# Second products of an expert block moved into the next block's first products, on one core of a Trainium2

### Which function is being tuned?

```python
def clamped_swiglu(hgu):
    gate, up = jnp.split(hgu, 2, axis=-1)
    gate = jnp.minimum(gate, SWIGLU_LIMIT)
    up = jnp.clip(up, -SWIGLU_LIMIT, SWIGLU_LIMIT)
    return gate * jax.nn.sigmoid(SWIGLU_ALPHA * gate) * (up + 1)

def routed_moe(h, w_router, b_router, w1, b1, w2, b2):
    ...
    def expert_block(args):
        xb, e = args
        return clamped_swiglu(xb @ w1[e] + b1[e]) @ w2[e] + b2[e]

    yb = lax.map(expert_block, (xs, block_exp)).reshape(P, D)
    y = jnp.zeros((T, D), h.dtype).at[row_tok].add(yb * row_gate[:, None].astype(yb.dtype))
```

### Which lines change?

Block i-1's turn of the activation now stands after chunk 2 of block i's first products, and its second products after chunk 3, ahead of the gather; the turn of the gathered rows stands after chunk 5. Blocks 0 and the last keep their second products outside. The one counter of used chunks is split into one for chunks 0 to 7 and one for chunks 8 to 11, so SyncE's order of loads is the same. ScalarE scales the next block's columns into `xt` piece by piece as the pieces are used. VectorE lays the bias of a half (gate, then up) as soon as it has clipped that half, and TensorE waits for the up half's bias only at its first up product.

```diff
+            def wait_for_place(sp, last, c):
+                if c < 8:
+                    sp.wait_ge(first_used, last * 8 + (c + 1))
+                else:
+                    sp.wait_ge(second_used, last * 4 + (c - 7))
...
                         for c in range(12):
-                            sp.wait_ge(used, last * 12 + (c + 1))
+                            wait_for_place(sp, last, c)
                             load_expert_chunk(sp, e, c)
...
-                    def copy_turned(i):
+                    def copy_turned(i, previous=None):
                         act.wait_ge(loop["gather_turned"], i + 1)
...
                         for k in range(KT):
+                            if previous is not None:
+                                act.wait_ge(first_used, previous * 8 + (k + 1))
                             nc.scalar.activation(xt[:, k % 4, k // 4, :], ...
...
-                    with act.Fori(1, n) as i:
+                    with act.Fori(2, n) as i:
+                        copy_activation(i - 1)
                         copy_gathered(i + 1)
+                        copy_turned(i + 1, i)
                         sigmoid(i)
-                        copies(i)
+                    copy_activation(n - 1)
...
-                        pe.wait_ge(loop["bias_used"], i + 1)
+                        pe.wait_ge(loop["gate_bias_laid"], i + 1)
...
                             for half in range(2):
+                                if c == 0 and half == 1:
+                                    pe.wait_ge(loop["bias_used"], i + 1)
...
-                            ins.then_inc(used, 1)
+                            ins.then_inc(first_used, 1)
...
-                    def products_and_gather(i, load):
-                        def gather_between(c):
+                    def products_and_gather(i, load, load_before=None):
+                        def between(c):
+                            if load_before is not None and c == 2:
+                                turn_activation(i - 1)
                             if c == 3:
+                                if load_before is not None:
+                                    second_products(i - 1, load_before)
                                 gather_next(i)
+                            if c == 5:
+                                turn_gathered(i + 1)
...
                     with pe.Fori(3, n) as i:
+                        load_before = pe.value_load(plan[0:1, bass.ds(i - 1, 1)], min_val=0, max_val=E - 1)
                         load = pe.value_load(plan[0:1, bass.ds(i, 1)], min_val=0, max_val=E - 1)
-                        products_and_gather(i, load)
+                        products_and_gather(i, load, load_before)
                         scatter_last(i)
-                        second_products(i, load)
+                    load = pe.value_load(plan[0:1, bass.ds(n - 1, 1)], min_val=0, max_val=E - 1)
+                    turn_activation(n - 1)
+                    second_products(n - 1, load)
...
-                    def activation(i):
+                    def activation(i, load=None):
                         dve.wait_ge(loop["gate_summed"], i + 1)
                         nc.vector.tensor_scalar(gate_, PS[:, 4, :], 7.0, None, ALU.min).then_inc(loop["gate_clipped"], 1)
-                        dve.wait_ge(used, i * 12 + 8)
+                        dve.wait_ge(loop["gate_clipped"], i + 1)
+                        if load is not None:
+                            dve.wait_ge(bias_landed, load * 16 + 16)
+                            pass_on()
+                            lay_bias(range(2))
+                        dve.wait_ge(first_used, i * 8 + 8)
                         nc.vector.tensor_scalar(up, PS[:, 5, :], 7.0, -7.0, ALU.min, ALU.max).then_inc(steps, 1)
-                        dve.wait_ge(loop["gate_clipped"], i + 1)
+                        if load is not None:
+                            dve.wait_ge(steps, i * 8 + 5)
+                            pass_on()
+                            lay_bias(range(2, 4))
...
                     with dve.Fori(1, n) as i:
-                        activation(i)
-                        gates_of_slots(i, load_of(i + 1))
-                        lay_bias()
+                        activation(i, load_of(i + 1))
+                        gates_of_slots(i)
```

More of the change, by code:

```diff
@@ L2814, in routed_experts @@
             count = ranks[:, 0, :]
-            used = ctx.enter_context(nc.semaphore("expert_chunk_used"))
+            first_used = ctx.enter_context(nc.semaphore("expert_first_chunk_used"))
+            second_used = ctx.enter_context(nc.semaphore("expert_second_chunk_used"))
             steps = ctx.enter_context(nc.semaphore("block_steps"))
@@ L2819, in routed_experts @@
                 "pick_ready spread_ready gathered gathered_copied gate_summed gate_clipped sigmoid_ready act_ready act_turned "
-                "act_copied y_copied scattered bias_used ranked order_ready plan_ready plan_turned plan_copied gate_exp_ready gates_ready gates_spread "
+                "act_copied y_copied scattered gate_bias_laid bias_used ranked order_ready plan_ready plan_turned plan_copied gate_exp_ready gates_ready gates_spread "
                 "last_rows_ready gains_copied first_blocks_ready places_ready places_copied gates_turned gates_copied bias2_scaled gather_turned xt_copied "
@@ L2824, in routed_experts @@
             first_blocks = take(SM, sm, 1).bitcast(I32)
+            passed = take(SM, sm, 1)
             out_rows, squares = htok, take(PW, [0], 4, 512)
@@ L2919, in sigmoid, with copy_activation @@
                         nc.scalar.activation(sig, gate_, ACT.Sigmoid, scale=1.702).then_inc(loop["sigmoid_ready"], 1)
-                    def copies(i):
+                    def copy_activation(i):
                         act.wait_ge(loop["act_turned"], i + 1)
                         nc.scalar.copy(at_, PS[:, 7, :].rearrange("p (j g s) -> p j g s", j=4, g=2)).then_inc(loop["act_copied"], 1)
-                        copy_turned(i + 1)
                     act.wait_ge(loop["gates_turned"], 1)
@@ L2930, in _ @@
                     copy_gathered(1)
-                    copies(0)
-                    with act.Fori(1, n) as i:
+                    copy_activation(0)
+                    copy_turned(1)
+                    copy_gathered(2)
+                    copy_turned(2, 1)
+                    sigmoid(1)
+                    with act.Fori(2, n) as i:
+                        copy_activation(i - 1)
                         copy_gathered(i + 1)
+                        copy_turned(i + 1, i)
                         sigmoid(i)
-                        copies(i)
+                    copy_activation(n - 1)
                     def square_half(bank):
@@ L3071, in gather_next @@
                         gather()
-                    def products_and_gather(i, load):
-                        def gather_between(c):
+                    def products_and_gather(i, load, load_before=None):
+                        def between(c):
+                            if load_before is not None and c == 2:
+                                turn_activation(i - 1)
                             if c == 3:
+                                if load_before is not None:
+                                    second_products(i - 1, load_before)
                                 gather_next(i)
-                        first_products(i, load, beside=gather_between)
+                            if c == 5:
+                                turn_gathered(i + 1)
+                        first_products(i, load, beside=between)
                     def scatter_last(i):
@@ L3092, in spread_places, with turn_activation @@
                                 ins.then_inc(loop["places_ready"], 1)
-                    def second_products(i, load, beside=None):
+                    def turn_activation(i):
                         pe.wait_ge(loop["act_ready"], i + 1)
@@ L3099, in second_products @@
                         ins.then_inc(loop["act_turned"], 1)
-                        turn_gathered(i + 1)
+                    def second_products(i, load, beside=None):
                         pe.wait_ge(loop["act_copied"], i + 1)
@@ L3111, in second_products @@
                             if k % 2 == 1:
-                                ins.then_inc(used, 1)
+                                ins.then_inc(second_used, 1)
                     pe.wait_ge(loop["pick_ready"], 2)
@@ L3146, in spread_gates @@
                         spread_places(1)
+                    turn_activation(0)
+                    turn_gathered(1)
                     second_products(0, 0, beside=spread_gates)
-                    load = pe.value_load(plan[0:1, 1:2], min_val=0, max_val=E - 1)
-                    products_and_gather(1, load)
+                    load_of_1 = pe.value_load(plan[0:1, 1:2], min_val=0, max_val=E - 1)
+                    products_and_gather(1, load_of_1)
                     scatter_last(1)
```

(35 more changed lines are left out.)

### What did one profiled run look like?

How to read it: one execution, slowest core, us unless ns; L and a number is a source line. 1 busy time by engine, 2 the same in 40 slices (tenths; PEclk the granted TensorE clock), 3 DMA queues, 4 the chain that set the end, 5 groups by cost and what they waited for, 6 DMA issues and landing times. The chain is left out here.

```text
span 2306.2 us, 29645 instructions
## 1 busy us (share of the span) xinstructions
PE 2209.2 (96%) x10363; PEld 1188.4 (52%) x10364; DVE 1194.8 (52%) x2716; ACT 650.0 (28%) x1658; POOL 101.8 (4%) x234
## 2 busy tenths in 40 slices
PE   8999899999999999999999899999999999999997
PEld 3546685478744578777878633333333323333332
DVE  4989468453895563636745453334343333334334
ACT  3018442443221363336333321111111111111112
POOL 0001000000000051002001000000000000000000
PEclk9999999999999999999999999999999999999999
DMA  9670035301477103331241599989989998998998
GB/s 398 250 291 34 1 146 191 110 1 45 175 266 278 39 2 110 110 110 38 74 147 37 231 373 421 421 357 421 422 365 422 421 421 366 421 421 366 421 421 335
DMA packets 110280, 569.68 MB, mean 247 GB/s; under 512 B 11857, under 2 KB 13649, under 8 KB 51441
## 3 DMA queue, kind: packets, MB, share of 16 engines
q1 hardware_dynamic: 110192, 568.54, 61.6%
HBM read 567.46 MB, written 1.05 MB: 247 GB/s over the span
## 5 line engine op out<-in xcount | busy, mean ns | idle before, releaser
L3060 PE MATMUL PS<-BIG,PW 128*64 128x512 f32 x2304 | 514.1, 594 | 15.3 <-DMA BIG<-in_w 14.7
L3060 PEld LDWEIGHTS PS<-BIG,PW 128*64 128x64 f32 x2304 | 161.6, 137 | 353.6 <-issue 301.9
L3312 DVE TENSOR_SCALAR PW<-PS 128x512 f32<-128x512 f32 x36 | 24.9, 692 | 494.6 <-PE PS L3060 494.6
L3108 PE MATMUL PS<-BIG,PW 128*64 128x512 f32 x1152 | 255.4, 595 | 8.6 <-ACT PW L2923 8.6
L386 DVE SCALAR_TENSOR_TENSOR BIG<-BIG,COND_ROWS 128x1024 f32<-128x1024 f32 x128 | 153.4, 1221 | 24.9 <-DMA BIG<-in_w_ada_columns 24.6
L3108 PEld LDWEIGHTS PS<-BIG,PW 128*64 128x64 f32 x1152 | 79.2, 137 | 161.0 <-issue 142.7
L2900 ACT COPY BIG<-PS 128x512 f32<-128x512 f32 x37 | 21.7, 586 | 486.6 <-PE PS L3032 486.6
L1148 PE MATMUL PS<-HT,BIG 128*128 128x512 f32 (+1 forms) x448 | 152.0, 501 | 0.0
L1148 PEld LDWEIGHTS PS<-HT,BIG 128*128 128x128 f32 x448 | 85.1, 190 | 65.3 <-issue 60.3
L658 PE MATMUL PS<-HT,BIG 128*128 128x256 f32 x512 | 111.6, 379 | 1.4 <-PEq L863 1.4
L1553 PE MATMUL PS<-BIG,HT 128*128 128x512 f32 x256 | 110.0, 592 | 0.0
(11 more groups left out here) (547 smaller groups left out, 3171.6 us busy)
## 6 DMA issues: line engine op xcount, KB each, us to landing
BIG<-in_w SPq DMA_DIRECT2D x384, 1024.0 KB, 16.1
BIG<-in_l_w_ada_columns SPq DMA_DIRECT2D x40, 1024.0 KB, 7.2
BIG<-in_l_w_in SPq DMA_DIRECT2D x19, 2048.0 KB, 8.5
BIG<-in_w_ada_columns SPq DMA_DIRECT2D x24, 1024.0 KB, 7.1
BIG<-in_l_w_out SPq DMA_DIRECT2D x8, 2048.0 KB, 8.5
BIG<-in_w_in SPq DMA_DIRECT2D x7, 2048.0 KB, 8.1
BIG<-in_l_w_ada SPq DMA_DIRECT2D x4, 2048.0 KB, 17.9
BIG<-in_w_out SPq DMA_DIRECT2D x2, 2048.0 KB, 7.8
```

Source lines behind the costliest of these rows:

```text
L3060: ins = nc.tensor.matmul(PS[64 * g:64 * g + 64, 4 + half, :], xt[:, c % 4, c // 4, :], W[:, c, half * F + g * 512:half * F + g * 512 + 512 ...
L3108: ins = nc.tensor.matmul(PS[64 * g:64 * g + 64, 7, :], at_[:, k % 4, k // 4, :], W[:, 8 + k // 2, k % 2 * D + g * 512:k % 2 * D + g * 512 ...
```

### How long did it take before?

| | |
|---|---|
| time, median of 3 runs | 2306.31 us (2303.6 to 2308.85) |
| span of the profiled execution | 2306.2 us |
| TensorE busy | 2209.2 us, 96% |
| VectorE busy | 1194.8 us, 52% |
| ScalarE busy | 650.0 us, 28% |
| read from HBM | 567.46 MB |
| loads of expert chunks | 384, 1024.0 KB each, median 16.1 us from issue to landing |
| first products (L3060) | 2304 instructions, 514.1 us |
| second products (L3108) | 1152 instructions, 255.4 us |
| first products of the first and the last block start at or after | 1324.9 us, and until 2284.7 us |

### What was expected?

The prediction took weight transfers, not TensorE, to bound the expert loop: 2306 + 44 (gaps) + 3 (first release) + 6 (end) = 2359 us, less about 2 for overlapping waits, gave 2357 us, range 2325 to 2376.

### What happened to the run time?

The edit cost 2.4% of the run time.

| | before | after |
|---|---|---|
| time, median | 2307.58 us (2303.6 to 2309.55, 4 runs) | 2361.36 us (2359.95 to 2365.56, 4 runs) |
| ratio | | 1.0241, 95% interval 1.0226 to 1.0255 |
| span of the profiled execution | 2306.2 us | 2358.7 us |
| first product of the first block to last scatter (the loop) | 1324.91 to 2296.78: 971.9 us | 1320.44 to 2349.33: 1028.9 us |

The kernel became 53.8 us slower. The loop alone grew by 57.0 us; in the profiled execution it began 4.5 us sooner, and the granted clock in the untouched stretch ahead of it, from 1000 to 1200 us, was 0.99 instead of 0.97.

What follows compares the result with a forecast made beforehand.

Steps and rivals of the forecast that it cites:

- the weights for the limit: Expert loop: weight transfers at about 422 GB/s set the pace, 29.9 us per 12-chunk expert against TensorE's 26.1 us per block.
- The three gaps: Transfers around each two-block expert: queue empty for 5.0, 6.4 and 7.2 us, together 18.6 against 7.5 before.
- everything behind chunk 8 waits: SyncE's loads: chunks 8 to 11 are released mid following block, and fixed issue order delays everything behind them; no separate size.
- The term for the gaps: Transfers around the four two-block experts: 11 us more at each, four times, 44 us.
- The start: First release of chunks 8 to 11: adds some 3 us, for part of it may be absorbed.
- The deduction: Whole sum: about 2 us taken off for waits that overlap.
- The end: End of loop: TensorE trails the last landing by 6 us more, as previous second products stand before chunk 4.
- The way to the other side: Expert loop: transfers' lead absorbs later releases, TensorE sets the pace without 0.44 us per block, giving 2290 us; faster 0.09.

### Why was the prediction right, and where it was off?

**Main cause.** The weights of an expert fill twelve places of 1 MB: chunks 0 to 7 for the first products, 8 to 11 for the second. A block is 64 token slots of one expert, and four of the 32 experts have two blocks. The change made the kernel 54 us slower (2307.58 to 2361.36) because it frees the places of chunks 8 to 11 of the expert weights in the middle of the following block, while SyncE still issues its loads in the order 0 to 11: it stands waiting for the place of chunk 8 while places of lower chunks are already free for the expert after. Apart from the start of the loop, only around the four experts with two blocks do the transfers have to wait for TensorE, and there they stood still for 18.7 us instead of 7.6: 11.1 us more, four times. With the loads issued in the order in which places come free, and nothing altered on the computing engines, the changed kernel took 2312.9 us; for that SyncE's loop was also written out, which was not run by itself.

**What sets the pace.** The prediction took the weights for the limit: 29.9 us of transfer for an expert, against 26.1 us of TensorE for a block. That held. With half of every chunk left unloaded the kernel before went from 2308.1 to 2285.9 us and the changed one from 2361.4 to 2287.1 us; the loss was gone. TensorE's 96% busy share before hid this: the page of the profile puts its waits for weights at 14.7 us, yet after the start of the loop transfers ran at about 422 GB/s but for one gap in a cycle of 187 or 217 us. The Trainium skill, Perfetto Trace Analysis, Identifying the Most-Contended Engine, says that the busy share of matmuls is not a good measure of how close a kernel is to roofline. In this trace too the share, 96%, did not tell what set the pace of the loop. The Trainium skill, HBM Reference, Specifications (TRN2), has a core that streams alone at about 425 GB/s; the 422 GB/s here agree.

**The three gaps.** Predicted were 5.0, 6.4 and 7.2 us around a two-block expert: the place of chunk 0 freed late, then that of chunk 4 (behind the second products and the gather), then that of chunk 8 (inside the block after). The trace shows 5.2, 6.1 and 7.4 us. Predicted were 11 us more in each of four cycles; the three full cycles, from one expert's second block to the next such expert's, grew by 10.5, 11.4 and 11.1 us.

**That everything behind chunk 8 waits.** The prediction said in one sentence that SyncE issues in a fixed order, so everything behind chunk 8 waits too. It turned out to be the deciding part: the changed order of loads gave back 48 of 54 us, although chunks 8 to 11 are freed as late as before that edit. The prediction summed the three gaps alike and did not see that a different order would remove nearly all of them.

**The ends of the loop: too small.** The loop grew by 57.0 us, against 44 + 3 + 6 - 2 = 51 predicted. The term for the gaps holds: from 1500 us to the last bytes the transfers fell short of 422 GB/s by 78.2 us instead of 33.3, 44.9 more, against 44. The terms around it were too small:

- The start: "some 3 us" for the first release of chunks 8 to 11. From the first product of the loop to 1500 us the transfers fell short of 422 GB/s by 11.6 us instead of 7.3: 4.3 us more.
- The deduction: 2 us for waits that overlap. No row stood behind it, and the traces show nothing to take off: counted from the loop's first product the last bytes came 49.1 us later, against 44 + 3 - 2 = 45.
- The end: "TensorE trails the last landing by 6 us more". The last scatter trailed the last bytes by 12.3 us instead of 4.4, 7.9 us more. The term left out the last block's own chain: with the bias laid inside it and nothing to cover it, TensorE idles 1.78 and 0.75 us there instead of 0.20 and 0.24, 2.1 us more. The other 5.8 us are what the term counted.

That the forecast came within 4.4 us (2357 against 2361.4) although the loop was missed by 6 us is in part luck: the medians differ by 53.8 us, less than the loop's 57.0, and in the profiled executions the untouched part ahead of the loop was 4.5 us shorter after the change, at a slightly higher granted clock.

**What SyncE waits for.** The prediction read a row of SyncE's waits (81.1 us in four waits, the longest 22.2) as waiting for chunks to be used. It is the wait ahead of the load of the bias, for VectorE to have laid the last one. The gap hangs on the use of chunk 0 all the same: before the change SyncE issued that bias at 1916.47 and stood until 1923.77, when the first chunk of the second block, begun at 1921.69, had been used. So the count of gaps did not suffer from it.

**The way to the other side.** The strongest rival in the prediction was that TensorE sets the pace; then the change would save its 0.44 us of idle per block, down to 2290 us. Transfers have no such lead here, as the loss shows. And where they were given one, by loading half of each chunk, the block fell only from 26.08 to 25.94 us: the work that fills the idle time splits the first products, and two chunks ahead of such a split took 3.54 us instead of 3.43. Before and after were then level (2285.9 and 2287.1 us; the runs of the latter spread over 9.6 us). So this gain was put too high by a factor of three even where it applied.

**How far the place decides.** The second products of the block before stand after chunk 3. After chunk 1 the kernel took 2347.1 us, after chunk 5 it took 2456.6 us, with the same instructions. The sign of both followed from counting releases; the sizes were off by 10 and 15 us (24 less expected and 14 measured, 80 more expected and 95 measured). In the earlier case the transfers around a two-block expert gained 4.0 us instead of the 5.1 counted (15.0 us short of 422 GB/s instead of 19.0). In the later case the granted clock, 0.966 on average, may be part of it.

### What carries over to other kernels?

When work that reads a buffer is deferred to hide a wait, ask first what that buffer is the place for: count, from one landing, when each place comes free and when the queue reaches it. An engine that issues loads in a fixed order stands at the place that comes free latest, so a changed order of use needs the same change in the order of loads; here that was worth 48 of 54 us. And before filling an idle time, look at its size in the rows: 0.44 us a block was all there was to win, and only 0.14 of it was had, with the transfers out of the way.

### What did the runs show of the hardware?

TensorE's granted clock fell in some of the new waits for weights. In the kernel after, a wait of 2.34 us was followed by first products at about half the rate, while after an equal wait of 2.38 us, 108 us earlier, they ran at full rate. The windows of 2021 to 2025 us (busy us of PE, PEld, DVE, ACT, POOL, then the granted clock, the busy share and rate of the transfers) and the timeline around the two waits show it:

```profile
2021.00:2025.00 4.00, 3.34 (x10) 0.94 (x12) 3.93 (x8) 0.00 (x0) 0.00 (x0) 0.61 1.02 426
```

```profile
1913.22 1.94 PE L3078 MATMUL PS<-BIG,PW 128*64 128x512 f32 x8 [2.38 <-DMA BIG<-in_w]
...
2021.66 7.07 PE L3078 MATMUL PS<-BIG,PW 128*64 128x512 f32 x24 [2.34 <-DMA BIG<-in_w]
```

The 0.61 is a mean over the lower level (0.50, 1.2 GHz), which the stretch from 2022 to 2025 us shows, and the upper (1.00, 2.4 GHz). Three chunks took 7.07 us, where 5.37 is usual; but with chunks landing every 2.49 us TensorE would have waited for the third in any case, so little of this delay (some 0.3 us by these figures, an estimate) could reach the end. With the second products after chunk 5 the waits were longer, 4 to 5 us, and the 32 products behind one of them, of 4.05 us, took 9.70 us instead of 7.04. The Trainium skill, TensorE: Matmul & The Clock Gate, HAM oscillation, describes a kernel in which waits for DMA between short batches of matmuls drop the clock again and again; the traces here agree in kind. A run with this mechanism taken away was not made.
